# Which engine issues the value pages of a merged attention stage: GpSimd or SyncE

### Which function is being tuned?

```python
k_past = cache_k[i, page_table].reshape(DB, past_len, DIFF_HEADS, 2, DIFF_DH)
v_past = cache_v[i, page_table].reshape(DB, past_len, DIFF_HEADS, DIFF_DV)
...
s_past = jnp.einsum('bqhcd,bkhcd->bhcqk', q, k_past).astype(F32) * scale
s_new = jnp.einsum('bqhcd,bkhcd->bhcqk', q, k).astype(F32) * scale
s_new = jnp.where(jnp.tril(jnp.ones((T, T), dtype=bool)), s_new, -jnp.inf)
a = jax.nn.softmax(jnp.concatenate([s_past, s_new], axis=-1), axis=-1)
w = (a[:, :, 0] - lam * a[:, :, 1]).astype(v.dtype)
return (jnp.einsum('bhqk,bkhv->bqhv', w[..., :P], v_past)
        + jnp.einsum('bhqk,bkhv->bqhv', w[..., P:], v))
```

### What does the change do?

The value pages' issues move from GpSimd's program into SyncE's loop over the key pages. In each pass SyncE issues a group of key pages and then, every other pass at first and in every pass from the ninth step on, a group of value pages, after the wait that GpSimd had for the slot. The loop runs eight passes longer, for the last value groups. GpSimd keeps only the scaling of the output weights.

```diff
             first_of = {1: KR, 2: 22, 3: 38}
-            for n in range(KR, NKV):
+            for n in range(KR, NKV + KR + LAG - VR):
                 for h, first in first_of.items():
                     if first <= n < first + HEAD_PARTS:
...
                         load_head(sp, io, m, scr, h, n - first, qk_in[h], v_in[h])
-                sp.wait_ge(d["ring_filled"], ring.filled(("keys", n - KR, H - 1)))
-                load_pages(sp, m, io["cache_k"], m.kr, n % KR, k_page_in[n % KR], n)
+                t = n - KR
+                if n < NKV:
+                    sp.wait_ge(d["ring_filled"], ring.filled(("keys", t, H - 1)))
+                    load_pages(sp, m, io["cache_k"], m.kr, n % KR, k_page_in[n % KR], n)
+                j = t - LAG + VR if t >= LAG else t // 2
+                if t >= LAG or (t % 2 == 0 and j < VR):
+                    if j >= VR:
+                        sp.wait_ge(d["pv_done"], j - VR + 1)
+                    load_pages(sp, m, io["cache_v"], m.vr, j % VR, v_page_in[j % VR], j)
...
         @block.gpsimd
         def _(gp):
-            for n in range(NKV):
-                if n < VR:
-                    gp.wait_ge(d["ring_filled"], ring.filled(("keys", 2 * n, H - 1)))
-                else:
-                    gp.wait_ge(d["pv_done"], n - VR + 1)
-                load_pages(gp, m, io["cache_v"], m.vr, n % VR, v_page_in[n % VR], n)
-
             gp.wait_ge(gain_set, 2)
```

### What did one profiled run look like?

One profiled execution on the slowest core, in us unless ns is written; L12 is line 12 of the kernel. 1 busy time (PEld: TensorE's weight loads), 2 busy tenths in 40 slices (PEclk: granted clock), 3 DMA queues, 4 the chain that ended last, 5 costly groups with the idle time before them and its releaser, 6 DMA issues. The chain is left out here.

```text
span 2070.0 us, 35207 instructions
## 1 busy us (share of the span) xinstructions
PE 1876.4 (91%) x13412; PEld 1723.4 (83%) x13412; DVE 977.5 (47%) x1356; ACT 609.0 (29%) x1086; POOL 399.9 (19%) x393
## 2 busy tenths in 40 slices
PE   4999999566799898996899999999999999999898
PEld 4999999453466666664898999999999999998798
DVE  4224720486577676775334343334343333436543
ACT  4113321432465554554232111111111111113320
POOL 1112320341123233334112011011101101104210
PEclk9999999696899999999899999999999999999899
DMA  4333530204899999996311111111111111110221
GB/s 138 96 84 85 161 95 20 64 3 122 263 311 327 335 316 333 314 314 201 111 46 47 41 50 43 42 52 31 51 42 51 41 42 52 31 52 21 84 63 44
DMA packets 195486, 239.03 MB, mean 115 GB/s; under 512 B 13425, under 2 KB 136258, under 8 KB 195330
## 3 DMA queue, kind: packets, MB, share of 16 engines
q1 hardware_dynamic: 174850, 169.76, 26.9%
q0 software_dynamic: 20480, 67.13, 9.9%
HBM read 215.44 MB, written 16.92 MB: 112 GB/s over the span
## 5 line engine op out<-in xcount | busy, mean ns | idle before, releaser
L150 PE MATMUL psum<-h_hi,w_hi 128*128 128x364 f32 x1248 | 279.1, 332 | 1.7 <-issue 1.7
L150 PE MATMUL psum<-h_lo,w_hi 128*128 128x364 f32 x1248 | 276.8, 331 | 0.0
L150 PE MATMUL psum<-h_hi,w_lo 128*128 128x364 f32 x1248 | 275.4, 329 | 0.0
L2070 ACT ACTIVATE w_hi<-w_raw 128x1024 fp32r<-128x1024 f32 x66 | 68.8, 1059 | 583.7 <-PE psum L150 564.4
L150 PEld LDWEIGHTS psum<-h_hi,w_hi 128*128 128x128 f32 x1248 | 215.6, 189 | 3.9 <-issue 3.1
L150 PEld LDWEIGHTS psum<-h_lo,w_hi 128*128 128x128 f32 x1248 | 217.7, 189 | 0.0
L150 PEld LDWEIGHTS psum<-h_hi,w_lo 128*128 128x128 f32 x1248 | 216.8, 189 | 0.0
L2046 POOL TENSOR_TENSOR w_raw<-w_raw,gains 128x1024 f32<-128x1024 f32 x42 | 84.9, 2022 | 645.0 <-DMA w_raw<-in_w_ffn_gate 356.4
L1154 POOL DMA_DIRECT2D dec_v<-in_cache_v x256 | 137.5, 537 | 347.5 <-issue 346.9
L150 PE MATMUL psum<-x_hi,w_hi 128*128 128x364 f32 x792 | 188.8, 347 | 10.5 <-DVE x_lo L1903 6.6
L150 PE MATMUL psum<-x_hi,w_lo 128*128 128x364 f32 x792 | 176.6, 332 | 0.0
(11 more groups left out here) (262 smaller groups left out, 2798.5 us busy)
## 6 DMA issues: line engine op xcount, KB each, us to landing
dec_k<-in_cache_k SPq DMA_DIRECT2D x256, 256.0 KB, 5.3
dec_v<-in_cache_v POOLq DMA_DIRECT2D x256, 256.0 KB, 5.2
w_raw<-in_w_in SPq DMA_DIRECT2D x25, 512.0 KB, 3.9
w_raw<-in_w_ffn_gate SPq DMA_DIRECT2D x22, 512.0 KB, 3.8
w_raw<-in_w_ffn_up SPq DMA_DIRECT2D x22, 512.0 KB, 3.8
w_raw<-in_w_ffn_down SPq DMA_DIRECT2D x22, 512.0 KB, 4.3
feat_swap<-feat_n SPq DMA_DIRECT2D x32, 136.5 KB, 2.4
x_in<-in_x_prompt SPq DMA_DIRECT2D x4, 1024.0 KB, 8.2
```

The costliest lines, as they stand in the source:

```text
L150: ins = pe.matmul(out[:, c, 0:SPAN], w(k), x(k)[:, c * SPAN:c * SPAN + SPAN], start=n == 0 and w is whi and x is xhi, stop=n == len(ks) - ...
L2070: act.activation(m.whi[:, slot], m.raw[:, u], ACT.Copy).then_inc(s["w_hi"], 1)
```

### What were the times without the change?

| what | value |
|---|---|
| time, median of 3 | 2063.23 us |
| the profiled execution: time, span | 2071.64 us, 2070.0 us |
| its mean granted TensorE clock | 0.959 |
| TensorE matmul busy | 1876.4 us (91%) |
| VectorE busy | 977.5 us (47%) |
| ScalarE busy | 609.0 us (29%) |
| GpSimd busy | 399.9 us (19%) |
| hardware queue 1 | 169.76 MB, 26.9% of 16 engines' span |
| software queue 0 (the value pages) | 67.13 MB, 9.9% |

### What was predicted before the run?

The prediction took SyncE's page issues as the new bound: the last key page 128 us later, the tail unchanged, 3 us for output weight loads; 2063 + 131 is 2194 us, with 2170 to 2215 us as the range.

### Faster or slower?

The kernel now needs 6.8% more time.

The changed kernel takes 2205.65 us, the median of three runs (2203.72 to 2206.17), against 2063.23 us before. The ratio is 1.0678, with a 95% interval from 1.0639 to 1.0717: 142 us slower.

The account below looks back on a forecast made before the run.

Parts of the forecast that it names:

- The bound moves to SyncE's instructions: In the merged attention stage, SyncE's eight page issues at 1.10 us make 8.8 us a step, against 6.5 us before.
- Most of the 1.10 us is the read of the page number: In SyncE's page issues, a page takes 1.10 us, most of it reading the page number; the DMA instruction is 337 ns.
- 464 page issues and 27 head loads, 526 us: SyncE's issues up to the last key page: 510 us for pages, 16 us for head loads; last key page 128 us later.
- The tail stays at about 50 us: From last key page to last value product: about 50 us as before, because 36 value pages at 1.10 us fit.
- Three microseconds for the loads of the output weights: At the end of SyncE's issues, w_out loads come behind the last value pages, which adds 3 us.
- The rival: SyncE's issue gaps close and the ordered queue ends part of TensorE's 41.0 us waiting: about 2040 us; chance of faster 0.03.
- GpSimd's relief: Taking 256 page issues from GpSimd gives nothing, since nobody waited long for its pages.

### Why was the prediction right?

The prediction was 2194 us, with 2170 to 2215 us as its range; the measured time is 2205.65 us.

**The bound moves to SyncE's instructions: right.** The prediction said that a page costs SyncE 1.10 us, by the spacing of its issues in the trace of before, and that eight pages take 8.8 us where a step took 6.5 us. After the change a group of keys and one of values take 8.81 us. SyncE waited 7.3 us in all for the key transposes, 101.4 us before; TensorE waited 241.6 us for key pages, 41.0 us before. The main cause of the 142 us is this: eight pages a step cost SyncE more time in its own instructions than a step had taken. With the page numbers as constants, and the 512 issues in the same queue, the same order and behind the same waits, the changed kernel took 2051.8 us. With the table kept, but one read for four page numbers, it took 2101.6 us, which gives back 104 us. So neither the one queue nor the order of keys and values is what costs the time. With only half of the value groups on SyncE, six pages a step, the kernel took 2085.4 us, 21 us above before. The Trainium skill, "DMA: Bandwidth & Descriptors", section "Issuing engines are not separate DMA queues", says that DMAs issued by several engines save only the sequencer's time, which "is usually small relative to the DMA itself". The first half agrees with this case, as only SyncE's time was lost. The second doesn't: at 327 GB/s, the rate of the DMA engines before, 256 KB take 0.8 us, and on SyncE a page takes 1.10 us with the read of its number and 0.52 us without. The measurement decides.

**Most of the 1.10 us is the read of the page number: too large.** The prediction put most of a page's cost down to the read. Four more reads behind each group of key pages, put into the kernel before, lengthened the group by 2.15 us, 0.54 us a read. With one read for four pages the issues stand 0.52 us apart, which leaves 0.58 us of the 1.10 us for a read. So a page is about half read and half address and issue, and of the read the load from SBUF is 0.27 us; the rest are register instructions and gaps. The sum did not depend on the split, since it was built on the whole 1.10 us. The Trainium skill, "DMA: Bandwidth & Descriptors", section "Latency and other measured facts", gives about 600 ns as the floor of a `tensor_load`. The trace does not agree: the instruction of this name takes 269 ns here, and a read with its register instructions 0.54 us. The measurement decides.

**464 page issues and 27 head loads, 526 us: too short by 13 us.** This is the term that was mis-sized: SyncE's time from its first burst of key pages to the last key page, with 1.10 us for a page and 0.6 us for each load of a part of a prompt head. It was 539 us. The head loads are not the reason: the 26 of them in this stretch took 16.5 us, and 16 us were forecast. Of the difference 3.4 us are waits for TensorE (2.1 us and 1.3 us), which the sum had at nothing, and 4.8 us are page DMA instructions that took longer than their usual 0.34 us, some up to 1.4 us. The remaining 5 us or so lie spread over the other instructions and gaps of the pages; what stretched them stays open. The last key page left 139 us later than before; the forecast was 128 us.

**The tail stays at about 50 us: nearly.** From the last key page to the last value product it was 50.2 us before and is 44.8 us after. The 36 value pages that are issued behind the last key page took 39.8 us and did fit.

**Three microseconds for the loads of the output weights, which now stand behind the last value pages: not seen.** From the last value product to the end it is 1094.8 us before and 1095.5 us after. By the profiled spans the sum is 141.3 us on SyncE, less 2.2 us for an earlier start, less 5.4 us in the tail, and 0.7 us: 134.4 us. The medians lie 142.4 us apart and not 134.4 us, as the profiled execution of before took 8.4 us more than its median.

**The rival, in which the gaps between SyncE's issues close and the ordered queue gives some time back, at 2040 us: half true at most.** The gaps did not close: the issues of a burst stand 1.10 us apart as before. But no loss from the ordered queue is seen either. With constant page numbers the kernel with this queue was 12 us faster than the kernel before, and TensorE waited 10.4 us for key pages instead of 41.0 us. How much of this comes from the queue and how much from SyncE's shorter key issues, from GpSimd's relief or from taking the cache's pages in order, no run here separates.

**TensorE's clock**, as granted, fell in the stage from 0.98 to 0.89 of full speed from 600 to 900 us, means that lie between the levels of 1.2 and 2.4 GHz; TensorE had been busy 269.9 us of these 300 us before and 223.9 us after. With the changed kernel and constant page numbers it was busy 276.2 us at a clock of 0.99. So the lower clock goes with the idling, and it is not what set the pace: SyncE hardly ever waited for TensorE.

### What carries over to other kernels?

An engine that only issues DMAs, as SyncE does here, has a budget too, though the profile counts none of it as busy: take the spacing of its issues in an unhindered burst from the timeline, multiply by the issues of one step, and compare it with the step. Here 1.10 us x 8 = 8.8 us against 6.5 us decided the case, and moving half of the value groups cost 21 us where moving all cost 142 us. Where addresses come from a table, read several entries with one load: that alone brought a group of four pages from 4.40 to 3.45 us. It is no full cure, as 1.37 us of those 3.45 us are still the read.

### What was not expected of the hardware?

- Getting one page number from SBUF into a register costs SyncE 0.54 to 0.58 us, though its load instruction takes 0.27 us in the trace; two register instructions, 0.15 and 0.02 us, and gaps are the rest. Four numbers with one load cost 1.37 us: the load takes 0.30 us, and the two register instructions come four times. They presumably check the bounds that the kernel gives with each read (`min_val`, `max_val`); no run here leaves the bounds out.
- A DMA whose page number is known costs SyncE 0.44 us (constant address) to 0.52 us (address from a register) from issue to issue, where the trace shows the DMA instruction itself as 0.43 and 0.33 us.
- One hardware queue filled from one engine carried 337 GB/s from 600 to 900 us, with constant page numbers, no less than the 327 GB/s of a hardware and a software queue together before.
